# Encoder layer on 8 cores: a first chunk in halves, three loads moved, the last block by column halves, a new order

### Which function is being tuned?

```python
h = rms_norm(x, ln_mix_g)
q, k, v, u, gate_logits = split(h @ w_in)           # w_in is 1024 x 6144
o = diff_attention(q, k, v, rel_bias_table, lam)    # 8 heads, two softmax maps each, chunk-causal
y_attn = (rms_norm(o, subln_g) * (1 - lambda_init)) @ w_proj_attn
y_pool = multiscale_pool(u, w_pool_grp, pool_scale) @ w_proj_pool   # windows 2, 4, 8, 16
g_attn, g_pool = split(sigmoid(gate_logits))
x = x + (g_attn * y_attn + g_pool * y_pool) @ w_out
h = rms_norm(x, ln_mlp_g)
x = x + square(relu(h @ w_mlp_up)) @ w_mlp_down     # 4096 wide
out = rms_norm(x, ln_final_g)
```

### What does the change do?

- The first chunk of x and the first weight unit are loaded, copied and subtracted in two halves of 512 columns each. TensorE begins with token blocks 0 to 3 once the first halves are ready, and waits for the second half of x before block 4.
- The loads of token blocks 0 and 1 (`x_tok`) are issued one unit later.
- The near bias of head 1 is fetched after the last pooling map has been computed.
- The core's own x block (`x_own`) is fetched after `pp` also is done; the final gain (`fin_bc`) after MLP step `up.5`. The broadcast MLP gain (`mlp_bc`) is gone: the gain is a column, applied when the transposed x_mid is evicted, in four pieces of 128 columns on ScalarE and four on VectorE, and the VectorE multiply ahead of the transpose is gone.
- The memory that `mlp_bc` held becomes a third slot of the kind `w_raw_own`.
- The last `down` block does all four units for columns 0 to 511, then all four for 512 to 1023. Sum of squares and epsilon go into the bias of the final square root. The last scaling is parted at column 640.
- All four lists of the plan are in a new order.

```diff
-OWN_RAW = 2
+OWN_RAW = 3
-X_AHEAD = (1, 1, 4, 4, 4, 4, 4, 4)
+X_AHEAD = (2, 2, 4, 4, 4, 4, 4, 4)
 START = """
-    h.0 w VX.0 h.1 h.2 w VX.1 h.3 h.4 VX.2 norm.0 norm.1 R.0 rstd.0 h.5 w VX.3 ...
+    first.x first.w h.0 VX.0 w h.1 h.2 w VX.1 VX.2 h.3 h.4 norm.0 norm.1 R.0 rstd.0 w VX.3 h.5 ...
...
-    K.0.1 l.d.3 w e.K.0.1 w w w lin.u.2 e.lin.u.2 lin.u.3 e.lin.u.3 tp.z.0 e.tp.z.0 lin.q.0 l.tp.z.0 w w e.lin.q.0 w tp.z.1 lin.map.0
-    lin.q.1 e.tp.z.1 e.lin.map.0 w l.tp.z.1 w w lin.map.1 e.lin.map.1 e.lin.q.1 w dots lin.map.2 tp.q.0 e.tp.q.0 l.tp.q.0 l.K.0.1
-    e.lin.map.2 w tp.map.0 lambda e.tp.map.0 lin.map.3 w e.lin.map.3
...
+    e.lin.q.0 tp.z.1 lin.q.1 e.lin.map.0 w e.tp.z.1 l.tp.z.1 w w lin.map.1 e.lin.map.1 tp.q.0 e.lin.q.1 lin.map.2 l.K.0.1 e.tp.q.0
+    l.tp.q.0 w e.lin.map.2 dots tp.map.0 w lambda lin.map.3
 MERGE = """
-    o_norm.7.8 w lin.pp.3 w e.lin.pp.3 tp.o.1 e.tp.o.1 l.tp.o.1 w pre.lin.pa.0 w pre.lin.pa.1 w w pre.lin.pa.2 pre.lin.pa.3 w lin.pa.0
+    o_norm.7.8 w w lin.pp.3 w e.lin.pp.3 tp.o.1 e.tp.o.1 l.tp.o.1 w w pre.lin.pa.0 pre.lin.pa.1 w lin.pa.0 w pre.lin.pa.2 pre.lin.pa.3
...
+                    sp.dma_start(x_raw[:, 0, 0:HALF], x_chunks[0][:, 0:HALF]).then_inc(first_in[0], 16)
+                    sp.dma_start(raw_unit(0)[:, 0:HALF], weights[0][:, 0:HALF]).then_inc(first_in[1], 16)
+                    sp.dma_start(x_raw[:, 0, HALF:], x_chunks[0][:, HALF:]).then_inc(chunk_in[0], 16)
+                    sp.dma_start(raw_unit(0)[:, HALF:], weights[0][:, HALF:]).then_inc(w_landed[RAW[0][0]], 16)
...
+            load_near(0)
+            pool.wait_ge(lin_full, LIN[("lin", "map", NG - 1)] + 1)
+            load_near(1)
-            pool.wait_ge(lin_full, 1 + max(LIN[i] for i in LIN if i[0] in ("K", "V") or i[1] == "ga"))
-            pool.dma_start(x_own[:, :], x_blocks[0]).then_inc(late_in, 16)
-            pool.dma_start(mlp_bc[:, :], g_mlp.to_broadcast([P, D])).then_inc(late_in, 16)
-            pool.dma_start(fin_bc[:, :], g_final.to_broadcast([P, D])).then_inc(late_in, 16)
+            pool.wait_ge(lin_full, 1 + max(LIN[i] for i in LIN if i[0] in ("K", "V") or i[1] in ("ga", "pp")))
+            pool.dma_start(x_own[:, :], x_blocks[0]).then_inc(own_in, 16)
+            pool.wait_ge(lin_full, LIN[("up", NF - 3)] + 1)
+            pool.dma_start(fin_bc[:, :], g_final.to_broadcast([P, D])).then_inc(fin_in, 16)
...
+                    if item[1] == "h2":
+                        for k in range(4):
+                            g = KC + 4 * item[2] + k
+                            ins = act.activation(round_to(item, 0)[:, k], tp_bank(r)[:, k], ACT.Copy, scale=g_col[:, g:g + 1])
+                        ins.then_inc(tp_hi, 1)
...
+                    if f == NF - 1:
+                        for c in END_COLS:
+                            for i in range(FC):
+                                k = FC * f + i
+                                wait_unit(units[i])
+                                for x, w in PASSES:
+                                    ins = pe.matmul(down_ps[:, c], hid_t[x][:, k], unit(units[i], w)[:, c], start=False, stop=(i, x) == (FC - 1, 1))
+                            ins.then_inc(down_full, 1)
+                        continue
```

More of the change, by code:

```diff
@@ L57 @@
 X_PARTS = ((0, 2), (2, TB))
+END_COLS = (slice(0, HALF), slice(HALF, D))
+END_SPLIT = 640
 PACKED = 4 * P + GROUPS * PAD + 2
@@ L67 @@
 MAP_RAW = 4
-OWN_RAW = 2
+OWN_RAW = 3
 KEY_HI = 2
 START = """
[L92 to L95, removed]
-    K.0.1 l.d.3 w e.K.0.1 w w w lin.u.2 e.lin.u.2 lin.u.3 e.lin.u.3 tp.z.0 e.tp.z.0 lin.q.0 l.tp.z.0 w w e.lin.q.0 w tp.z.1 lin.map.0
-    lin.q.1 e.tp.z.1 e.lin.map.0 w l.tp.z.1 w w lin.map.1 e.lin.map.1 e.lin.q.1 w dots lin.map.2 tp.q.0 e.tp.q.0 l.tp.q.0 l.K.0.1
-    e.lin.map.2 w tp.map.0 lambda e.tp.map.0 lin.map.3 w e.lin.map.3
+    first.x first.w h.0 VX.0 w h.1 h.2 w VX.1 VX.2 h.3 h.4 norm.0 norm.1 R.0 rstd.0 w VX.3 h.5 VY.0 row.0 h.6 VY.1 VX.4 VY.2 VY.3 h.7
+    win w VX.5 norm.2 norm.3 VX.6 norm.4 d.0 VY.4 l.d.0 VY.5 norm.5 norm.6 d.1 l.d.1 w w VX.7 norm.7 rstd.1 VY.6 w V.0.0 VY.7 V.0.1
+    V.0.2 e.V.0.0 V.0.3 l.V.0.0 V.0.4 V.0.5 e.V.0.1 V.0.6 l.V.0.1 V.0.7 e.V.0.2 e.V.0.3 l.V.0.2 e.V.0.4 l.V.0.3 e.V.0.5 l.V.0.4 e.V.0.6
+    l.V.0.5 l.V.0.6 e.V.0.7 lin.u.0 w l.V.0.7 w w lin.u.1 w bias e.lin.u.0 e.bias e.lin.u.1 row.1 R.1 row.2 R.2 w K.0.0 K.0.1 d.2 d.3
+    e.K.0.0 l.d.2 l.K.0.0 e.K.0.1 l.d.3 w w w w lin.u.2 tp.z.0 e.lin.u.2 lin.u.3 lin.q.0 e.tp.z.0 e.lin.u.3 lin.map.0 l.tp.z.0 w w w
+    e.lin.q.0 tp.z.1 lin.q.1 e.lin.map.0 w e.tp.z.1 l.tp.z.1 w w lin.map.1 e.lin.map.1 tp.q.0 e.lin.q.1 lin.map.2 l.K.0.1 e.tp.q.0
+    l.tp.q.0 w e.lin.map.2 dots tp.map.0 w lambda lin.map.3
@@ L105 @@
[L105 to L112, removed]
@@ L120 @@
+    lin.out.2 lin.out.3 w w e.lin.out.2 e.lin.out.3
 """
 MLP = """
[L122 to L125, removed]
@@ L127 @@
+    down.5 w tp.hid.7 e.tp.hid.7 l.tp.hid.7 w w down.6 down.7
 """
@@ L286, with build @@
 N_UNITS = len(DONE)
-def build(nc, x, x_t, weights, rel_bias_table, g_pool, g_mlp, g_final, bias_select, g_cols, consts, future, out):
+def build(nc, x, x_t, weights, rel_bias_table, g_pool, g_final, bias_select, g_cols, consts, future, out):
     x_blocks = x.rearrange("(t p) d -> t p d", p=P)
@@ L375, in build @@
         pack = sb("pack", [P, PACKED])
-        g_col = sb("g_col", [P, KC])
+        g_col = sb("g_col", [P, 2 * KC])
         with ExitStack() as first:
@@ L440, in build @@
         future_in = sem("future_in")
-        late_in = sem("late_in")
+        own_in = sem("own_in")
+        fin_in = sem("fin_in")
         pool_bc_in = sem("pool_bc_in")
@@ L444, in build @@
         chunk_in = [sem(f"chunk_in{i}") for i in range(KC)]
+        first_in = [sem("first_x_in"), sem("first_w_in")]
+        first_hi = sem("first_hi")
+        first_lo = sem("first_lo")
         h_hi_ready = sem("h_hi_ready")
@@ L614, in _ @@
                         sp.dma_start(pack[:, :], consts).then_inc(pack_in, 16)
-                    if CHUNK_AHEAD[k] == u:
+                    if CHUNK_AHEAD[k] == u and k:
                         sp.dma_start(x_raw[:, k], x_chunks[k]).then_inc(chunk_in[k], 16)
@@ L619, in _ @@
                         load_x(t)
[L620 to L623, removed]
+                if u:
+                    load_unit(u)
+                else:
+                    sp.dma_start(x_raw[:, 0, 0:HALF], x_chunks[0][:, 0:HALF]).then_inc(first_in[0], 16)
+                    sp.dma_start(raw_unit(0)[:, 0:HALF], weights[0][:, 0:HALF]).then_inc(first_in[1], 16)
+                    sp.dma_start(x_raw[:, 0, HALF:], x_chunks[0][:, HALF:]).then_inc(chunk_in[0], 16)
+                    sp.dma_start(raw_unit(0)[:, HALF:], weights[0][:, HALF:]).then_inc(w_landed[RAW[0][0]], 16)
+            for c, ready in ((slice(0, END_SPLIT), y_ready), (slice(END_SPLIT, D), y_act_ready)):
+                sp.wait_ge(ready, 1)
+                sp.dma_start(out[:, c], y_out[:, c]).then_inc(out_stored, 16)
             sp.wait_ge(out_stored, 32)
@@ L673, in split_hi @@
                 wait_through(act, HI[u][2])
-                act.activation(unit(u, 0), raw_unit(u), ACT.Copy).then_inc(w_hi_ready, 1)
+                c = slice(0 if u else HALF, UNIT)
+                act.activation(unit(u, 0)[:, c], raw_unit(u)[:, c], ACT.Copy).then_inc(w_hi_ready, 1)
             def square(t):
@@ L698, in _ @@
                     act.wait_ge(tp_full, turned_by(item))
-                    act.activation(round_to(item, 0), tp_bank(r), ACT.Copy).then_inc(tp_hi, 1)
+                    if item[1] == "z":
+                        act.wait_ge(lin_full, LIN[("lin", "u", NG - 1)] + 1)
+                    if item[1] == "h2":
[3 more added lines that the diff above has]
+                        ins.then_inc(tp_hi, 1)
+                    else:
+                        act.activation(round_to(item, 0), tp_bank(r), ACT.Copy).then_inc(tp_hi, 1)
+                if item == ("first", "x"):
+                    act.wait_ge(g_in, 16)
+                    act.wait_ge(first_in[0], 16)
+                    act.activation(h_hi[:, 0, 0:HALF], x_raw[:, 0, 0:HALF], ACT.Copy, scale=g_col[:, 0:1]).then_inc(first_hi, 1)
+                if item == ("first", "w"):
+                    act.wait_ge(first_in[1], 16)
+                    act.activation(unit(0, 0)[:, 0:HALF], raw_unit(0)[:, 0:HALF], ACT.Copy).then_inc(first_hi, 1)
                 if kind == "h":
                     k = item[1]
-                    if k == 0:
-                        act.wait_ge(g_in, 16)
+                    c = slice(0 if k else HALF, S)
                     act.wait_ge(chunk_in[k], 16)
-                    act.activation(h_hi[:, k], x_raw[:, k], ACT.Copy, scale=g_col[:, k:k + 1]).then_inc(h_hi_ready, 1)
+                    act.activation(h_hi[:, k, c], x_raw[:, k, c], ACT.Copy, scale=g_col[:, k:k + 1]).then_inc(h_hi_ready, 1)
                 if kind == "rstd":
@@ L787, in _ @@
```

(79 more changed lines are left out.)

46 lines of the change are left out of this document (27 added, 19 removed).

### What did one profiled run look like?

One profiled execution on the slowest core, in us unless ns is written; L12 is line 12 of the kernel. 1 busy time (PEld: TensorE's weight loads), 2 busy tenths in 40 slices (PEclk: granted clock), 3 DMA queues, 4 the chain that ended last, 5 costly groups with the idle time before them and its releaser, 6 DMA issues.

```text
span 442.9 us, 6217 instructions; the slowest of 8 cores (432.0 to 442.9 us)
## 1 busy us (share of the span) xinstructions
PE 406.6 (92%) x2416; PEld 355.4 (80%) x2416; DVE 303.6 (69%) x413; ACT 255.0 (58%) x361; POOL 22.5 (5%) x40
## 2 busy tenths in 40 slices
PE   0999999949999999999999999996878999999984
PEld 0888888947989898988989889995867888888863
DVE  2477898867675654543557455886897789887872
ACT  3385664754555533333336265895665899788752
POOL 1000004001010101001010000010000000000000
PEclk9999999986999999999999999999899999999998
DMA  7999474990252410202306131799999999999941
GB/s 198 326 332 329 175 201 133 254 271 18 86 162 95 156 55 2 60 0 60 95 6 194 50 110 51 227 330 269 332 341 337 303 322 345 336 315 307 340 155 47
DMA packets 25740, 85.53 MB, mean 193 GB/s; under 512 B 4784, under 2 KB 4784, under 8 KB 25712
## 3 DMA queue, kind: packets, MB, share of 16 engines
q1 hardware_dynamic: 22608, 81.57, 57.3%
q0 software_dynamic: 2960, 3.57, 3.4%
q10 hardware_dynamic: 144, 0.00, 0.0%
HBM read 84.50 MB, written 0.57 MB: 192 GB/s over the span
## 4 chain that ended last, share of the span: by engine, by line
PE 61%; DMA 17%; DVE 9%; ACT 6%; SPq 3%; issue 3%; ACTq 0%; DVEq 0%
PE lin_ps L1125 18%; PE lin_ps L1114 10%; DMA w_raw<-in_weights 7%; PE lin_ps L1151 7%; PE s_ps L1224 5%; PE lin_ps L1208 5%; DMA x_tok<-in_x 5%; DMA w_raw_pt<-in_weights 5%; PE s_ps L1208 5%; DVE w_lo L806 3%; PE s_ps L1172 3%; ACT w_hi L674 3%; PE tp_ps L1195 2%; PE s_ps L1026 2%; SPq L605 1%
## 5 line engine op out<-in xcount | busy, mean ns | idle before, releaser
L806 DVE TENSOR_TENSOR w_lo<-w_raw,w_hi 128x1024 fp32r<-128x1024 f32 x81 | 97.4, 1220 | 33.5 <-ACT w_hi L674 33.0
L674 ACT ACTIVATE w_hi<-w_raw 128x1024 fp32r<-128x1024 f32 x81 | 83.9, 1056 | 21.8 <-DMA w_raw<-in_weights 13.7
L1125 PE MATMUL lin_ps<-h_lo,w_hi 128*128 128x512 f32 x128 | 51.7, 404 | 0.0
L1125 PE MATMUL lin_ps<-h_hi,w_lo 128*128 128x512 f32 x128 | 50.4, 394 | 0.0
L1125 PE MATMUL lin_ps<-h_hi,w_hi 128*128 128x512 f32 x128 | 50.4, 394 | 0.0
L722 ACT ACTIVATE k_hi<-k_raw 128x512 fp32r<-128x512 f32 x16 | 10.1, 631 | 48.6 <-DVE k_raw L886 48.6
L1114 PE MATMUL lin_ps<-w_lo,h_hi 128*128 128x256 f32 x128 | 36.6, 286 | 0.0
L1114 PE MATMUL lin_ps<-w_hi,h_hi 128*128 128x256 f32 x128 | 36.2, 283 | 0.0
L1114 PE MATMUL lin_ps<-w_hi,h_lo 128*128 128x256 f32 x128 | 36.2, 283 | 0.0
L1125 PEld LDWEIGHTS lin_ps<-h_lo,w_hi 128*128 128x128 f32 x128 | 24.4, 191 | 7.6 <-issue 2.5
L886 DVE TENSOR_TENSOR k_raw<-lin_ps,scale_bc 128x512 f32<-128x512 f32 x16 | 11.0, 689 | 27.0 <-PE lin_ps L1125 27.0
(11 more groups left out here) (304 smaller groups left out, 1025.0 us busy)
## 6 DMA issues: line engine op xcount, KB each, us to landing
w_raw<-in_weights SPq DMA_DIRECT2D x90, 512.0 KB, 10.2
w_raw_map<-in_weights SPq DMA_DIRECT2D x12, 512.0 KB, 19.5
x_raw<-in_x_t SPq DMA_DIRECT2D x8, 512.0 KB, 14.9
x_tok<-in_x SPq DMA_DIRECT2D x8, 512.0 KB, 20.0
w_raw_end<-in_weights SPq DMA_DIRECT2D x8, 512.0 KB, 18.5
w_raw_own<-in_weights SPq DMA_DIRECT2D x8, 512.0 KB, 18.5
scale_bc<-in_weights SPq DMA_DIRECT2D x4, 512.0 KB, 18.9
probs<-in_weights SPq DMA_DIRECT2D x4, 512.0 KB, 19.0
```

The costliest lines, as they stand in the source:

```text
L674: act.activation(unit(u, 0), raw_unit(u), ACT.Copy).then_inc(w_hi_ready, 1)
L806: dve.tensor_tensor(unit(u, 1), raw_unit(u), f32(unit(u, 0)), ALU.subtract).then_inc(w_lo_ready, 1)
L1125: ins = pe.matmul(lin_bank(item), unit(units[0], w)[:, cols(k, P)], h_t[x][:, k, cols(half, HALF)], start=(k, w, x) == (0, 0, 1), stop=(k, ...
```

### How long did it take before?

| | |
|---|---|
| time, median of 3 runs | 442.43 us (lowest 440.79) |
| profiled execution: its own time | 444.72 us |
| profiled execution: span of the slowest core (core 6) | 442.9 us |
| spans of the 8 cores | 432.0 to 442.9 us |
| granted TensorE clock, mean of a core | 0.978 to 0.996 |
| TensorE matmul busy | 406.6 us (92%) |
| TensorE weight load busy | 355.4 us (80%) |
| VectorE busy | 303.6 us (69%) |
| ScalarE busy | 255.0 us (58%) |
| ScalarE copy of one 128x1024 unit, mean | 1.056 us |
| VectorE subtraction of one 128x1024 unit, mean | 1.220 us |
| moved by DMA | 85.53 MB, mean 193 GB/s |

### What happened to the run time?

Change in run time: -1.5%.

The changed kernel takes 435.38 us (median of 4 runs, 434.81 to 436.76); the kernel before took 442.73 us (median of the 4 runs beside it). One of those four, at 472.68 us, fell in the chip's slower state, and the ratios here leave such runs out. The ratio is 0.9852, 95% interval 0.9822 to 0.9881: faster by 1.5%. The profiled execution took 436.76 us, with spans of 425.4 to 434.9 us; core 2 is the slowest, with a granted clock of 0.980. Matmuls are busy 405.6 us (406.6 before), so nearly all that has gone is waiting.

A forecast was written before the change was run, and what follows sets the result against it. The prediction took TensorE to bound most of the kernel (406.6 of 442.9 us are matmuls). Four wins of its idle time, less up to 0.5 us, were summed to 6 to 8 us: 442.4 - 7 = 435.4 us, range 430.5 to 440.5.

The forecast's parts named there:

- The start: Before the first matmul, which waits 10.8 us: halves start it about 3 us earlier, of which 1.5 to 2.5 us count.
- The first scores: TensorE idles 5.3 us there; putting the q copies ahead of a late unit's split wins 2 to 3 us.
- The merge: Stretch with 8 of 32 us idle and the DMA full: fewer broadcasts there win 2 to 3 us.
- A broadcast of 0.5 MB is gone and two more leave the stretch: In the merge: one fetch dropped and two moved out, each worth 1.7 us at 313 GB/s.
- The end: After the last unit, in flight 20.7 us: later halves leave one 0.70 us add on the chain, winning 0.5 us.
- the gain in eight small pieces: In the merge: applying the gain columns in eight small pieces gives back up to 0.5 us.
- the transfers, not TensorE, set the end: At the end: moved fetches collide with the last weights, new order stalls elsewhere; about 443.5 us, no separate chance given.

### Why was the prediction right?

Time, range and direction held: 435.4 us was forecast and 435.38 measured. That the figures agree so closely is luck. The forecast's four terms add up to 5.5 to 9.0 us, not to the 6 to 8 that it gave; the time before the first scores was counted too small, the merge too large, and these errors cancel.

**The main cause of the measured outcome.** The kernel reaches its first scores 6.0 us sooner, of 6.7 us won in all (mean span of eight cores, 436.6 to 429.9 us): the first matmul starts at 7.0 instead of 10.9 us, and from there to the first scores it takes 85.1 instead of 87.3 us. From the last scores on, a stream of weights that keeps the DMA full sets the end. It starts when TensorE gets there and frees the slots, so it starts 6.0 us sooner, and its length barely changed (last scores to last weight, 146.8 and 145.3 us). Within the profile of the kernel before the same is seen from core to core: last scores 7.7 us apart, last weights 145.6 to 147.9 us behind them. That the stream limits the changed kernel was shown in both directions. With 8 of 64 MLP weight units not fetched and all engine work kept, the MLP fell from 98.0 to 92.2 us and the ratio to the kernel before from 0.985 to 0.976; with three more fetches of the 0.5 MiB gain the ratio rose to 1.014, the last weight landing 9.2 us later.

**The start: "about 3 us earlier, count 1.5 to 2.5".** Right. The first matmul was 3.9 us earlier. With the first chunk and unit whole again it came 3.4 us later, the first scores 2.0 us later, and the time went back by 0.6% (2.7 us). So the full DMA behind the first matmul did take a part of the gain, as forecast, and about what was counted is left.

**The first scores: 2 to 3 us of a 5.3 us wait.** Too small, and the reason too narrow. Of the 6.0 us won before the first scores, the halves account for 2.0, so some 4 us are left for this term. The forecast saw the copies of q moved ahead of a late weight. That wait was 5.3 us on the one core that was read and 1.1 on core 0, and the changed kernel still has one of 5.6 us on its slowest core. With the old lists of start and attention the first scores came 3.0 us later. With the first x blocks and the near bias of head 1 fetched as before they came 3.5 us later, the kernel was back at a ratio of 0.997, and the start was still early (first matmul at 7.3 us). Order and fetches both matter, and the forecast gave these fetches no term.

**The merge: 2 to 3 us. This step failed.** It took idle time of TensorE in a stretch with a full DMA as time that can be won there. From the last scores to the MLP it did get 6.1 us shorter (62.1 to 56.0 us), more than forecast, but the MLP got 5.6 us longer (92.4 to 98.0): TensorE came 12.1 us sooner to the MLP, the last weight landed only 7.5 us sooner, and TensorE waited in the middle of the MLP instead, 4.3 us on the slowest core, with some slow clock behind it. So about 0.5 us of the 6.1 stayed won. With the old order of merge and MLP alone put back the ratio was 0.986, as with the new. The shift came from the late fetches and the extra slot: with those put back the merge was 5.6 us longer again and the MLP 4.5 us shorter. The new wait begins at most 1.6 us from the landing of the final gain, whose fetch was moved into the MLP, on all eight cores; with the old lists of merge and MLP it began some 30 us later, for about as long a time. How much of the longer MLP is this fetch's, and how much would have come anyway because TensorE arrived sooner, was not parted.

**"A broadcast of 0.5 MB is gone and two more leave the stretch", 1.7 us each.** Mis-sized, and misread in one fetch. The figure was bytes by bandwidth; three more such fetches delayed the last weight by 9.2 us, 3.1 us each. The own x block did not leave the merge: on the slowest core it was issued at 299.6 us and landed 8.9 us later, long ahead of the MLP. The final gain only moved within the stream, from the merge into the MLP. So one fetch is gone from the stream, and it got 1.5 us shorter. With fetches and slot as before the kernel lost 1.2%, of which its one profile explains a part only.

**The end: 0.5 us, and up to 0.5 us lost to the gain in eight small pieces.** The end gave 0.3 us (6.5 to 6.2 us from the last matmul's start). The pieces cost nothing that shows: the wait for the second transpose ahead of the MLP fell from 1.9 to 0.5 us, in a stretch where that is not worth anything.

**The rival "the transfers, not TensorE, set the end"** named the true limit and drew the wrong outcome from it, a time slower by a little, since it left out that the stream starts sooner. It was right that a fetch moved into the MLP meets late weights there. The forecast should have asked what starts the stream.

The four parts undone one by one (halves 0.6%, early order 0.5%, near bias and x blocks 1.2%, fetches and slot 1.2%) sum to 3.5%, more than the 1.5% that all bring together. They hang on each other, and none of these figures is a share of the win. The 0.6% and the 0.5% are little more than the intervals of the ratios (about 0.3% either way for each of the two kernels compared), and the changed kernel was measured in another series than they were.

### What carries over to other kernels?

- In a stretch with a full DMA, don't count TensorE's idle time as winnable. Find what starts the stream and what it carries: time won before its start passes through, apart from what earlier transfers absorb, while of 6.1 us won behind it 5.6 came back as a wait and its slow clock later on.
- Read the same milestones on all cores. The longest wait of the slowest core (5.3 us here) was 1.1 us on another; the mean gain was 2.2 us.
- An earlier start is kept only if the transfers behind it are put in the order of their need as well: with two early fetches put back, the first matmul stayed 3.6 us early and the kernel lost 1.2%.

### What did the hardware show unexpectedly?

- Weight units loaded as 112 instead of 128 rows moved at 252 instead of 321 GB/s on core 4, with the DMA busy in both (248 to 302 instead of 319 to 321 GB/s over the eight cores). "HBM Reference" of the Trainium skill, Specifications (TRN2), gives about 358 GB/s for each of two cores that stream together, and the full units' 321 GB/s lie 10% below it; the 112 rows fall well short of both, and why was not tried.
- A fetch of a 4 KB row spread over 128 rows delayed the last weight by 3.1 us (three fetches, 9.2 us), where a weight unit of the same 512 KB takes 1.6 us at 321 GB/s. While one such row was fetched in the MLP of the changed kernel, the DMA moved 277 GB/s at a share of 0.96.
- A wait of 4.3 us in the MLP cost more than itself: core 2's MLP took 98.9 us, against 92.2 us in the kernel with eight weight units not fetched, whose MLP has no such wait, and the granted clock was 0.78 and 0.88 in the two stretches of 10 us around and after it.
